# Layer 0's dense products of the context in four banks beside the latent's scan in the other four

**Profiler page.** One profiled execution on the slowest core, in us unless ns is written; L12 is line 12 of the kernel. 1 busy time (PEld: TensorE's weight loads), 2 busy tenths in 40 slices (PEclk: granted clock), 3 DMA queues, 4 the chain that ended last, 5 costly groups with the idle time before them and its releaser, 6 DMA issues.

```text
span 3410.8 us, 53769 instructions
## 1 busy us (share of the span) xinstructions
PE 3126.0 (92%) x22240; PEld 2709.2 (79%) x22240; DVE 2083.0 (61%) x2938; ACT 1424.3 (42%) x2019; POOL 289.7 (8%) x334
## 2 busy tenths in 40 slices
PE   8999999998999999899997788888999889996898
PEld 8987887897987788798775677777888767785796
DVE  5876645687876654667556667644333467585555
ACT  5455444445445544454554323323232344313444
POOL 2000000000000000000201122111000001042000
PEclk9999999999999999999998889878999999987999
DMA  9865545786966555497640000012332233400554
GB/s 262 283 191 161 169 149 170 225 268 217 275 222 178 143 176 161 159 272 246 212 143 30 2 9 3 3 51 70 95 96 95 67 87 87 136 1 21 147 179 142
DMA packets 457693, 477.58 MB, mean 140 GB/s; under 512 B 18560, under 2 KB 348480, under 8 KB 457472
## 3 DMA queue, kind: packets, MB, share of 16 engines
q1 hardware_dynamic: 435968, 398.71, 39.2%
q0 software_dynamic: 21504, 75.72, 6.7%
HBM read 473.31 MB, written 1.05 MB: 139 GB/s over the span
## 4 chain that ended last, share of the span: by engine, by line
PE 74%; DVE 15%; ACT 6%; issue 4%; DMA 1%; POOL 0%; DVEq 0%; SPq 0%; ACTq 0%; POOLq 0%
PE banks L319 20%; PE banks L321 20%; PE banks L320 20%; DVE weights_lo L305 2%; ACT weights_hi L297 1%; PE banks L4830 1%; PE banks L4055 1%; PE banks L3919 1%; DVE arena L4476 1%; PE banks L1352 1%; DVE third_weights_split L305 1%; DVE arena L1498 1%; PE banks L4149 1%; PE banks L4801 1%; DVE first_input_split L1363 1%
## 5 line engine op out<-in xcount | busy, mean ns | idle before, releaser
L305 DVE TENSOR_TENSOR weights_lo<-raw_weights,weights_hi 128x1024 fp32r<-128x1024 f32 (+3 forms) x436 | 515.0, 1183 | 384.4 <-ACT weights_hi L297 351.1
L297 ACT ACTIVATE weights_hi<-raw_weights 128x1024 fp32r<-128x1024 f32 (+3 forms) x436 | 445.0, 1023 | 585.1 <-PE banks L321 555.2
L270 DVE TENSOR_TENSOR weights_lo<-raw_weights,weights_hi 128x1024 fp32r<-128x1024 f32 x152 | 186.6, 1229 | 372.4 <-ACT weights_hi L263 184.6
L319 PE MATMUL banks<-first_input_split,weights_hi 128*128 128x256 f32 (+1 forms) x1204 | 344.6, 286 | 11.2 <-DVE weights_lo L305 4.2
L321 PE MATMUL banks<-first_input_split,weights_lo 128*128 128x256 f32 (+1 forms) x1204 | 342.3, 284 | 0.0
L320 PE MATMUL banks<-first_input_split,weights_hi 128*128 128x256 f32 (+1 forms) x1204 | 340.2, 283 | 0.0
L263 ACT ACTIVATE weights_hi<-raw_weights 128x1024 fp32r<-128x1024 f32 x152 | 160.8, 1059 | 402.5 <-PE banks L321 396.9
L305 DVE TENSOR_TENSOR third_weights_split<-raw_weights,third_weights_split 128x1024 fp32r<-128x1024 f32 (+1 forms) x192 | 229.7, 1196 | 149.4 <-ACT third_weights_split L297 127.2
L297 ACT ACTIVATE third_weights_split<-raw_weights 128x1024 fp32r<-128x1024 f32 (+1 forms) x192 | 198.6, 1035 | 234.1 <-PE banks L321 224.8
L319 PE MATMUL banks<-work_split,weights_hi 128*128 128x512 f32 (+2 forms) x792 | 275.9, 348 | 11.8 <-DVEq L2563 7.2
L320 PE MATMUL banks<-input_split,weights_hi 128*128 128x512 f32 (+2 forms) x792 | 273.6, 345 | 0.0
(11 more groups left out here) (661 smaller groups left out, 7216.6 us busy)
## 6 DMA issues: line engine op xcount, KB each, us to landing
raw_weights<-in_w_ffn_gu SPq DMA_DIRECT2D x176, 512.0 KB, 5.3
raw_weights<-in_w_in SPq DMA_DIRECT2D x144, 512.0 KB, 3.6
raw_weights<-in_mlp_w SPq DMA_DIRECT2D x128, 512.0 KB, 3.9
arena<-in_ada_w POOLq DMA_DIRECT2D x96, 512.0 KB, 5.6
raw_weights<-in_w_ffn_down SPq DMA_DIRECT2D x80, 512.0 KB, 4.3
raw_weights<-in_w_branch SPq DMA_DIRECT2D x48, 512.0 KB, 3.5
raw_weights<-in_hy_w_in SPq DMA_DIRECT2D x48, 512.0 KB, 4.2
raw_weights<-in_ssd_w_in SPq DMA_DIRECT2D x48, 512.0 KB, 3.8
```

The costliest lines, as they stand in the source:

```text
L270: last = v.tensor_tensor(self.w_lo[:, u % 2, :], self.raw[:, u, :], self.w_hi[:, u % 2, :].bitcast(F32), ALU.subtract)
L297: last = s.activation(hi, raw, ACT.Copy)
L305: last = v.tensor_tensor(lo, raw, hi.bitcast(F32), ALU.subtract)
L319: pe.matmul(out, left_hi, right_hi, start=start, stop=False)
```

**Old kernel.**

- time, median of 3 (range): 3412.11 us (3405.64 to 3416.12)
- profiled execution's own time: 3412.58 us
- its span: 3410.8 us
- PE busy: 3126.0 us, 92%
- VectorE busy: 2083.0 us, 61%
- ScalarE busy: 1424.3 us, 42%
- mean granted clock: 0.953
- HBM read: 473.31 MB

**Computes.**

```python
def hybrid_mixer(h_lat, h_ctx, ...):
    ...
    yc, sf, sb = wkv_bidir(rc, (s_zero, s_zero))
    yl, _, _ = wkv_bidir(rl, (sf, sb))
    a_lat = rwkv_output(yl, rl, r_k, ln_w, ln_b)
    ...
    out_lat = jnp.concatenate([a_lat, subln(o_l, t_len)], axis=-1) @ w_out
    ...
    out_ctx = jnp.concatenate([a_ctx, subln(o_c, l_ctx)], axis=-1) @ w_out
    return out_lat, out_ctx

def sq_relu_mlp(h, w1, w2):
    return jnp.square(jax.nn.relu(h @ w1)) @ w2

# second_block, layer 0
ol, oc = hybrid_mixer(hl, hc, ...)
xl = xl + mod_l[2] * ol
hl = rmsnorm_2(xl, norm2_g[li]) * (1.0 + mod_l[4]) + mod_l[3]
xl = xl + mod_l[5] * sq_relu_mlp(hl, mlp_w1[li], mlp_w2[li])
xc = xc + mod_c[2] * oc
hc = rmsnorm_2(xc, norm2_g[li]) * (1.0 + mod_c[4]) + mod_c[3]
xc = xc + mod_c[5] * sq_relu_mlp(hc, mlp_w1[li], mlp_w2[li])
```

**Change tried.** The scan's groups are dealt out anew. The second pair of groups does the context's two tiles of the backward direction only; the first pair does all four tiles forward and then the latent's two tiles backward. With the second pair's four banks free, the context's outputs, projection and feed-forward run as one stream of units in banks 4 to 7, and after each half of a unit's products the scan's groups emit a step. The latent's outputs, projection and feed-forward follow on the same stream, so each of the two sequences now has its own passes over `w_out`, `w1` and `w2`, with 256 tokens in the up product's matmuls. The hidden values are kept in other places of the arena, and the staging buffers are two. The old code of the projection and the shared feed-forward of layer 0 is taken out; the functions that it called are still used by layer 1.

```diff
--- before.py
+++ after.py
 STAGGER = 25
+DOWN_CUT = 24
 MOD_SLOTS = 7
...
         for i, (stretch, u) in enumerate(self.todo):
-            if due is not None and stretch.whole and self.take(due):
+            if due is not None and (stretch.whole or stretch.flushed) and self.take(due):
                 due = None
...
 
+def rows_part(c, pieces, first, end, k_chunks, w_rows, late, ready=None):
+
+    w_v = w_rows.rearrange("(k p) n -> p k n", p=P)
+
+    def product(pe, banks, u, part, hi, lo):
+        k, tokens, staged = first + u, slice(part * P, (part + 1) * P), c.staged_slot(stretch.numbers[u])
+        for half in range(2):
+            columns = slice(half * BANK, (half + 1) * BANK)
+            last = c.three_products(pe, c.ps[:, 4 + 2 * part + half, :], staged[:, 0, tokens],
+                                    staged[:, 1, tokens], hi[:, 0, columns], lo[:, 0, columns], k == 0,
+                                    k == k_chunks - 1)
+        return last
+    stretch = Stretch([(w_v[:, k:k + 1, :], (1, D)) for k in range(first, end)], product, whole=True, late=late,
+                      ready=ready, pieces=pieces[first:end])
+    stretch.last_of = k_chunks - 8 - first if first == 0 else None
+    return stretch
+
...
@@ -4250,15 +4280,28 @@
             v.wait_ge(g.chain.steps_done, g.chain.steps)
             v.memset(g.whole_inv_t[after, :, ahead], 0.0).then_inc(g.chain.steps_done, 1)
         g.chain.steps += 1
-        for n, tile in enumerate(orders[g.d]):
-            yield from chunk(g, tile, n == 0)
+        for tile in order:
+            yield from chunk(g, tile, tile == orders[g.d][0])
 
     attend, tiles = c.attend, c.rows_chains
     attended, mixing = [], c.chains[0]
     attention = [latent_attention(c, m, n, attend[n], attended) for n in range(2)]
-
-    def outputs():
-
+    second_state = [None, None]
+
+    def first_half(q):
+        g = groups[q]
+        yield from scan(g, orders[0], chain_ends([mixing] + attend))
+        g.turn(1)
+        while second_state[q] is None:
+            yield
+        yield from scan(g, orders[1][2:], second_state[q])
+
+    def second_half(q):
+        g = groups[2 + q]
+        yield from scan(g, orders[1][:2], chain_ends([mixing] + attend))
+        second_state[q] = chain_ends([g.chain])
+
+    def norms():
         attention_ends = chain_ends(attend)
         yield from attention_norms(c, m, tiles[0], attention_ends)
 
...
         c.params += 2
-        params = 16 * c.params
-        for tile in (2, 3, 1, 0):
+
+    def stepped(sides):
+        for side in list(sides):
+            if side in sides and next(side, True):
+                while side in sides:
+                    sides.remove(side)
+
+    scans = [first_half(q) for q in range(2)]
+    running, context_scans, normed = attention + attention, [], None
+    ticks = 0
+    while running or context_scans or normed or ticks < STAGGER:
+        stepped(running)
+        stepped(scans)
+        stepped(context_scans)
+        if normed:
+            stepped(normed)
+        ticks += 1
+        if normed is None and not running and ticks >= STAGGER:
+            context_scans, normed = [second_half(q) for q in range(2)], [norms()]
+    scanned = chain_ends(c.scans[2:4] + tiles[0:1] + attend)
+    params = 16 * c.params
+    hidden = [cols(c.arena, 2 * HYB + i * D, 2, BANK) for i in range(6)] + [cols(c.arena, 16384, 2, BANK)]
+    hidden = [[part[:, 0, :], part[:, 1, :]] for part in hidden] + [[cols(c.arena, 4 * HYB - BANK, BANK), m.g_up]]
+    pieces = [hidden[k // 4][k % 4 // 2][:, k % 2 * SEQ:(k % 2 + 1) * SEQ].unsqueeze(1) for k in range(4 * KD)]
+    c.staged_slots = [cols(c.low_split, 0, NT, HYB)[:, :, 0:SEQ], cols(c.gaps_split, 0, 2, 1280)[:, :, 0:SEQ]]
...
+    o = rows[:, :, Q_AT:Q_AT + RW]
+    w_out, w1, w2 = a["hy_w_out_2"][0], a["mlp_w1_2"][0], a["mlp_w2_2"][0]
...
+    def outputs(seq, x, bank, free):
+        mine = tiles[2 * seq:2 * seq + 2]
+        order = (2, 3) if seq else (1, 0)
+        beside = [delta_rule_output(c, m, tile, tiles[tile], bonus, gain, shift, params, y_ends[tile]) for tile in order]
+        while beside:
+            stepped(beside)
+            yield
...
+        pe_waits(free)
+        for t, ch in enumerate(mine):
+            tile = 2 * seq + t
+            feature_major(c, ch, (y_all[:, tile, :], o[:, tile, :]), x, t, bank + 2 * t)
+            yield
...
+    def projected(i, x, residual, name, temp, fixed, ready):
+        columns = slice(i * BANK, (i + 1) * BANK)
...
+        return Stretch(token_units(w_out, i * BANK), tokens_times(c, x), None, vector, fixed=fixed, ready=ready)
+
+    def expanded(i, x, fixed, ready):
...
+        return Stretch(feature_units(w1, four_from(i * BANK)), features_times(c, x), scalar, vector, after_scalar=True,
+                       fixed=fixed, ready=ready)
+
...
+    def drained(name):
+        while name not in made:
+            stepped(sides)
+
+    def context_output():
+        yield from outputs(1, x_main, 4, scanned)
+        made["context"] = context_ends()
+        pool_waits(made["context"])
+        for t in range(NT):
+            c.load(parked[t], a["ctx_2"][0, t * P:(t + 1) * P, :].rearrange("p (b n) -> p b n", b=2))
+        made["parked"] = 16 * c.params
+        yield from gate_of("context_out", 1, 2, cols(c.arena, 2 * HYB + 2 * D, D), 6, made["context"])
+        made["context_gate"] = True
+
+    def context_input():
+        while not outs[1].emitted:
+            yield
+        yield from modulated_pair(c, 1, parked, cols(c.arena, 2 * HYB, NT, D), x_main, cols(small, 232, NT), 4,
+                                  (c.taken_by_vector, outs[1].taken), which=1)
+        made["context_input"] = context_ends()
+
+    def latent_output():
+        for tile in (0, 1):
             while len(y_ends[tile]) < 2:
                 yield
-            yield from delta_rule_output(c, m, tile, tiles[tile], bonus, gain, shift, params, y_ends[tile])
-
-    running = attention + attention + [scan(g, chain_ends([mixing] + attend)) for g in groups[0:2]]
-    ticks, late = 0, False
-    while running:
-        for s in list(running):
-            if s in running and next(s, True):
-                running = [x for x in running if x is not s]
-                if s in attention and not any(x in running for x in attention):
-                    running.append(outputs())
-                    late = True
-        ticks += 1
-        if late and ticks >= STAGGER:
-            running += [scan(g, chain_ends([mixing] + attend)) for g in groups[2:4]]
-            late = False
-    scan_ends = chain_ends(c.scans + [mixing] + attend)
-
-    @c.block.tensor
-    def _(pe):
-        for semaphore, value in scan_ends:
-            pe.wait_ge(semaphore, value)
+        ends = chain_ends(c.scans[0:2])
+        yield from outputs(0, x_late, 0, ends)
+        made["latent"] = latent_ends()
+        yield from gate_of("latent_out", 0, 2, c.par[:, D:2 * D], 2, made["latent"] + ends)
+        yield from gate_of("context_mlp", 1, 5, c.par[:, 0:D], 0, made["latent"] + ends)
+        made["latent_gates"] = True
+        while not late_outs[1].emitted:
+            yield
+        yield from modulated_pair(c, 0, halved_tiles(c.h), cols(w, 3072, NT, D), x_main, cols(small, 236, NT), 0,
+                                  (c.taken_by_vector, late_outs[1].taken), which=1)
+        made["latent_input"] = latent_ends()
+
+    def context_sum():
+        while downs[1].multiplied is None:
+            yield
+        yield from added(1, downs[1], "context_mlp", parked, halved_tiles(c.hc), cols(w, D, NT, D))
+        made["context_sum"] = context_ends()
+        yield from gate_of("latent_mlp", 0, 5, c.par[:, 2 * D:3 * D], 4, made["context_sum"])
+        state_space.append(StateSpace(c, a))
+        made["latent_gate"] = True
+
+    def first_ready():
+        drained("context_gate")
+        pe_waits(made["context"])
+
+    def second_ready():
+        pe_waits([gates["context_out"].made])
+
+    def input_ready():
+        drained("context_input")
+        pe_waits(made["context_input"])
+
+    def late_ready():
+        drained("latent_gates")
+        pe_waits(made["latent"] + [gates["context_mlp"].made])
+
+    def late_second_ready():
+        pe_waits([gates["latent_out"].made])
+
+    def late_input_ready():
+        drained("latent_input")
+        pe_waits(made["latent_input"])
+
+    def last_ready():
+        drained("latent_gate")
+        pe_waits(made["context_sum"] + [gates["latent_mlp"].made])
+
...
+    outs = [projected(i, x_main, parked, "context_out", context_temp, 4 + 2 * i, (first_ready, second_ready)[i])
+            for i in range(2)]
+    ups = [expanded(i, x_main, 4 + 2 * (i % 2), input_ready if i == 0 else None) for i in range(8)]
+    downs = [rows_part(c, pieces, 0, DOWN_CUT, 4 * KD, w2, 0), rows_part(c, pieces, DOWN_CUT, 4 * KD, 4 * KD, w2, 2)]
```

(158 more changed lines are left out.)

75 lines of the change are left out of this document (37 added, 38 removed).

**Estimate beforehand.** PE was taken to bound the kernel, with holes in the scan and around the two seams. 38 + 20 + 10 - 10 - 10 = 48 us less gave 3364 us; with more wait, 3362 us, range 3310 to 3420.

**Outcome.** Slower: a run takes 1.1% more time than it did.

The kernel became slower. In one comparison it took 3449.73 us (median of four runs, 3446.98 to 3451.65) against 3410.52 us before; the ratio is 1.0114, with a 95% interval of 1.0096 to 1.0132. That is 39 us more, where 48 us less had been forecast, and outside the range of 3310 to 3420 us.

The account below looks back on a forecast made before the run.

Parts of the forecast that it names:

- 38 us from idle time in the scan: Scan, 1850 to 2250 us: PE idles 76 us, only the latent's half gets company, so 38 us are won.
- 20 us from the clock: Latent's half of the scan: granted clock rises from 0.87 to near 1, up to 20 us on some 160 us.
- 10 us at the seams: Of 22 us idle between 2250 and 2400 and 17 us after 2700, about 10 us are saved.
- 10 us for narrower products: 1,536 feature-major products stream 256 columns instead of 768 with 512: 183 against 173 us, 10 us more.
- 10 us of new waits: Latent's projection, norm, up and down behind the scan: a little wait ahead of each, 10 us, then a little more.
- what it costs: Dense part: 10 us for 256-column products, weights of 72 units split twice within DVE's room, 10 us of wait.
- The term for the up products: Feature-major products: 256 columns at 119 ns against 512 at 225 ns, 183 against 173 us, 10 us more.
- the second splitting: Weights of all 72 units are split twice, which DVE has room for; no time was charged.
- the gain beside the latent's half of the scan: Context's dense work, about 195 us, beside the latent's scan: 38 us of idle time and up to 20 of clock.
- The way to the other side: Latent's scan: six chunks in two chains outlast the stream by about a chunk, 100 us; about 3440 us; slower 0.12.

**Why the prediction was wrong.**

The prediction's base holds. PE bounds this part of the kernel; no work is taken away; and what can be won is PE's idle time and its low clock. It forecast 38 us from idle time in the scan, 20 us from the clock and 10 us at the seams, against 10 us for narrower products and 10 us of new waits, 48 us less in sum. Measured was 39 us more: 3449.73 against 3410.52 us.

**The main cause** is that doing the context and the latent in two separate passes over the weights costs 44 us, far more than the 10 us for narrower products, and the overlap that is to pay for it wins only about 20 us. With the passes separate, the scan dealt out as before and nothing overlapped, the kernel took 3467.21 us against 3406.75 us. Its dense part (projection, norm and feed-forward) took 464.6 us instead of 420.3 us, 44 us more: 22 us of them PE's work and 22 us PE's waiting, 14.2 us of it for the split hidden values of the down passes. The overlap then brought the ratio to before from 1.0171 down to 1.0114.

**The failed step: "what it costs".** The term for the up products was right in kind and size: 768 products of 256 columns pass at 120 ns each, so 1,536 need 184 us, where 768 of 512 columns took 174 us at 227 ns. The Trainium skill, TensorE: Matmul & The Clock Gate, section "Back-to-back issue gap", states about 131 ns sustained for a product of 512 columns. The trace does not agree: here it is 227 ns, and the measurement decides. Three terms were missing.

- The down pass, the product with w2, lost its pace. A unit of w2 (128 rows of 1024 columns, loaded and split together) used to carry 24 products and 5.4 us of PE time; it now carries 12 and 2.7 us, while its splits take 1.06 + 0.40 us on ScalarE and then 1.23 + 0.42 us on VectorE. With two buffers that chain can start only when PE has left the buffer, so a unit takes 3.1 us. The latent's pass took 99.3 us, and 89.2 us with the staging (the copy and split of the hidden values, the 0.40 and 0.42 us) left out. The kernel then took 3433.63 us, 16 us less, of which about 10 lie in this pass. The forecast put the second splitting at nothing, since VectorE had room for it, and that looked at the busy share. It was the latency of the chain per unit that counted, at 50% busy.
- The scan and the stream, as the dense products laid beside it are called here, change places 111 times on PE between 2155 and 2460 us. At full clock a product of the stream with a scan step behind it takes 209 ns (256 columns) or 318 ns (512) to the next start, where the stream's own follow in 120 and 228 ns; a scan product with the stream behind it takes 148 ns, where the scan's own follow in a few tens of ns. An estimate from these starts is about 10 us.
- Each sequence now has its own norm, its own gates and its own wait for them: after the scan PE waits 3.7 us twice for gates between 2460 and 2560 us, and 5.4 us for the latent's outputs.

**The failed step: the gain beside the latent's half of the scan, 38 us of idle time and 20 us of clock.** The 38 us were half of the 76 us that PE was idle from 1850 to 2250 us, but the halves are not equal: 50.8 of the 76 us lay before 2101 us, in the context's half, where nothing new could run. From there to the scan's end the kernel before had 171.5 - 145.1 = 26.4 us of idle time, so 38 us were not there to win. Nor did the 10 us at the seams come: from the end of the scan through the norm PE was idle for 20.9 us before and for 20.0 us after. In all, PE's idle time in layer 0, from 2101 us to the last product, rose from 48.1 to 59.5 us. The time at half clock stayed at 92.2 us; PE was busy in 66.1 instead of 76.6 us of it, which is worth 5 us. The stretch of scan and stream together itself came near what was expected: 304 us with PE busy for 287 and a granted clock of 0.96. But a hole of 54.5 us had opened ahead of it, in which PE was busy for 36.5 us at a mean clock of 0.53. There the context's outputs, one dependent step after the other on VectorE and ScalarE, end in the gate, and only two scan chains run beside them. Before, these steps lay inside a scan of four chains. The forecast counted them as covered. With that chain left out, and the weight splits of the stream's first units no longer queued on ScalarE ahead of the scan's steps, the kernel took 3423.28 us, 26 us less but still 0.45% above before. So the hole is a second cause and not the main one.

**Both together.** With the hole's work and nearly all of the staging left out the kernel was level with before, at a ratio of 1.0004 (0.9991 to 1.0017). The clock's gain had then come, 29 us in the trace of its fastest run, somewhat more than the 20 forecast, and PE's added work took 22 of them. The idle time in layer 0 had hardly fallen, 46.2 against 48.1 us: the latent's outputs, norm and gates stand behind the scan with little beside them. The 38 us were the step's largest error.

**The way to the other side** that was named, the latent's two scan chains outlasting the stream by a chunk, was not what happened. The scan's last step ended at 2460 us, and the stream had 17 us of the context's units left to run before it needed the latent's outputs. PE was busy for 287 of the 304 us beside them, so the chains' slower pace cost little there. Only with the hole gone did they come out last, and then PE waited 12.3 us for the latent's outputs. That the figure given for this way, about 3440 us, lies near the measured 3449.73 us is luck: the cause was another.

What stays open: how the 32.5 us that the dense products took more in PE time counted as if at full clock (393.2 to 425.7 us) divide exactly. The terms above give 10 for the narrow up products, 8 of the last down pass that show as busy time (95.2 us against 384 products at 227 ns), and about 5 for the stream's side of the changes of place; the last was not tested by itself, and some 9 us have no term. Nor was a third weight buffer tried.

**What to carry to other kernels.**

To fill the idle time of a latency-bound stretch, a shared pass over weights had to be split in two. Price that first and by itself, for every unit: PE time per unit against the whole split chain per unit divided by what the buffers let overlap, not against busy shares. Count the idle time that can be won only in the stretch where the new work can stand, and not as a share of the whole. Then look at what must run between the two streams. Work that was free inside a wide scan becomes an exposed chain at the moment when the wide scan ends, and it takes the clock down with it. Last, queue nothing that waits for a DMA ahead of another chain's short steps on an in-order engine.

**What the runs showed of the hardware.**

- At full clock 128 x 128 x 256 products followed each other at 120 ns and 128 x 128 x 512 ones at 227 ns, so halving the columns cost only 6% more PE time per column as long as the weights were there in time.
- The granted clock fell to half for one stretch of 51 us, from 2105 to 2156 us, in the kernel after. It fell inside a wait of PE of 6.6 us (2102.6 to 2109.2 us), stayed down while PE ran scan steps with gaps between them and waited another 3.0 and 5.5 us, and rose with the stream's first products. With the context's output chain left out and the first weight splits emitted later the longest such stretch was 20.5 us, at PE's wait of 12.3 us, and the time at half clock from 2101 us to the end of layer 0 fell from 92.2 to 44.4 us.
- Products of two kinds that change places on PE cost some 90 to 110 ns a change: 209 ns to the next start instead of 120 (256 columns), 318 instead of 228 (512 columns), and 148 ns instead of a few tens from the scan's small products to the stream.
